# Delta rule's half of the output projection for all tiles in the lead; twelve row buffers, four diagonals

## What was changed

- **Delta rule's half ahead of time.** Once route 0 has made the scores of tile 0, TensorE makes x + (delta rule's half of the projection) for tiles 1 to 4 (`add_halves`: per tile and half of the columns one product of x with the identity and four with w_o). For that SP has loaded the four chunks of w_o and the x rows of the four tiles into the last four row buffers in attend 0 (`load_halves`). ScalarE copies each tile's half out of PSUM (`keep_half`: tiles 1 and 2 after the scores' copies, tiles 3 and 4 after the first exponential of the gates), SP writes it to a DRAM scratch (`store_halves`). GpSimd waits for these four stores before the gather that first uses those buffers (unit 8). From route 1 on the load of x reads the scratch instead, and the projection has only the four chunks with `mixA`: the ring has 16 chunks for tile 0 and 12 for each other tile.
- **Tile 0's own first half** is made in attend 0, one chunk after every second head (`project_first`), into the experts' PSUM tile, where route 0 goes on with the other four chunks.
- **Scratch and copies move.** The gates' trip goes from the keys stage to attend 0, behind `load_halves`; ring chunks 4 to 7 are loaded there too. The window copy goes to the start of the delta stage and is waited for at its end.
- **Buffers.** `mixG` is given up after route 0. Row buffers 11 -> 12 (so `AHEAD` 6 -> 7), diagonals 5 -> 4.

The core of the diff:

```diff
 def keys_stage(...):
-            sp.wait_ge(gate_ok, 1)
-            for t in range(DEC_SEQ):
-                sp.dma_start(scratch["gates"][t], S.gates[t:NSAMP:DEC_SEQ, TILES - 1, :]).then_inc(gate_out, 16)
-            sp.wait_ge(gate_out, 16 * DEC_SEQ)
-            ...                                  # 16 reads into gates_s
-            sp.dma_start(O["win_sample"][0, :, 0:WIN - DEC_SEQ], I["state_win_kv"][0, :, DEC_SEQ:WIN])...
 def attend_prompt_stage(...):                    # SP, m == 0
                 sp.dma_start(ex.keys[:, :, :].rearrange("p h n -> p (h n)"), I["peer_keysT"]).then_inc(ex.keys_in, 16)
+                ex.load_halves(sp)
+                ...                              # 4 gate writes, wait, 16 reads
+                ex.weights(sp, 2 * W_SLOTS)
                                                  # PE, head loop
+                if m == 0 and i % 2 == 0 and 2 <= i <= 2 * GH:
+                    ex.project_first(pe, i // 2 - 1)
-SLOTS, D_SLOTS = 11, 5
+SLOTS, D_SLOTS = 12, 4
 def pool(...):
+            if j == SLOTS - 4:
+                pool.wait_ge(self.half_out, 16 * (TILES - 1))
 def pe(...):                                     # first unit of tile 0
+                        pe.wait_ge(self.half_ok, TILES - 1)
+    def chunk(self, m, k):
+        return k if m == 0 else CHUNKS + (CHUNKS - GH) * (m - 1) + k - GH
+    def load_halves(self, sp):
+        for k in range(GH):
+            sp.dma_start(self.w_half[:, k, :], self.I["w_o"][0][k * P:(k + 1) * P, :]).then_inc(self.wh_in, 16)
+        for m in range(1, TILES):
+            sp.dma_start(self.x_half[0:ROWS[m], m - 1, :], self.rows(m)).then_inc(self.xh_in, 16)
+    def add_halves(self, pe):
+        pe.wait_ge(self.wh_in, 16 * GH)
+        pe.wait_ge(self.xh_in, 16 * (TILES - 1))
+        for m in range(1, TILES):
+            r = ROWS[m]
+            if m >= 2:
+                pe.wait_ge(self.half_ok, m - 1)
+            for part in range(2):
+                c = slice(part * 512, part * 512 + 512)
+                pe.matmul(self.out[0:r, part, :], self.S.ident[0:r, 0:r], self.x_half[0:r, m - 1, c],
+                          start=True, stop=False)
+                for k in range(GH):
+                    mm = pe.matmul(self.out[0:r, part, :], self.S.mixG[:, k, m * P:m * P + r], self.w_half[:, k, c],
+                                   start=False, stop=(k == GH - 1))
+            mm.then_inc(self.half_mm, 1)
+    def keep_half(self, act, m):
+        act.wait_ge(self.half_mm, m)
+        act.activation(self.x_half[0:r, m - 1, :], self.out[0:r, :, :].rearrange("p a b -> p (a b)"), ACT.Copy)\
+            .then_inc(self.half_ok, 1)
+    def store_halves(self, sp):
+        for m in range(1, TILES):
+            sp.wait_ge(self.half_ok, m)
+            sp.dma_start(self.half_dram[m - 1, 0:ROWS[m], :], self.x_half[0:ROWS[m], m - 1, :]).then_inc(self.half_out, 16)
 def route_stage(...):                            # SP
-            ex.weights(sp, CHUNKS * (m + 1) + W_SLOTS)
+            ex.weights(sp, ex.chunk(m + 1, GH) + W_SLOTS)
+            if m == 0:
+                ex.store_halves(sp)
+                sp.wait_ge(ex.half_out, 16 * (TILES - 1))
                                                  # PE, after the scores
+            if m == 0:
+                ex.add_halves(pe)
```

More of the change, by code:

```diff
@@ L618, in _ @@
                 .then_inc(stored, 16)
-            sp.wait_ge(stored, 16 * (2 * TILES + DEC_BATCH + 1))
+            sp.wait_ge(stored, 16 * (2 * TILES + DEC_BATCH + 2))
         @block.vector
@@ L1867, in route_stage @@
         val = a.sb("val", [P, 2 * heads, TOPK])
+        ones_row = val[0:1, :, :].rearrange("p i k -> p (i k)") if not sample else a.sb("row_one", [1, P])[:, :]
         where = a.sb("where", [P, 2 * heads, TOPK], U32)
@@ L1882, in route_stage @@
         hres, xn = ex.hres[0:r, par, :], ex.xn[0:r, par, :]
-        gain, row_one = big[0:1, D_MODEL:2 * D_MODEL], a.sb("row_one", [1, P])
+        gain, row_one = big[0:1, D_MODEL:2 * D_MODEL], ones_row
         gain_in, one_ok, gain_mm = a.sem("gain_in"), a.sem("one_ok"), a.sem("gain_mm")
         acc = [a.ps(f"acc{i}", [P, 512]) for i in range(2)]
+        mixed = [ex.out[:, i, :] for i in range(2)] if m == 0 else acc
         tp = [a.ps(f"tp{i}", [P, 4, P]) for i in range(2)]
@@ L1920, in project @@
             def project(out, lhsT, first, since, until):
-                for k in range(KD):
-                    c = CHUNKS * m + first + k
+                ks = range(GH if first == 0 else 0, KD)
+                for k in ks:
+                    c = ex.chunk(m, first + k)
                     pe.wait_ge(ex.ring_in[c % W_SLOTS], 16 * (c // W_SLOTS + 1))
@@ L1983, in _ @@
                 c = slice(part * 512, part * 512 + 512)
-                last = dve.tensor_tensor(hres[:, c], acc[part][0:r, :], hres[:, c], ALU.add)
+                last = dve.tensor_tensor(hres[:, c], mixed[part][0:r, :], hres[:, c], ALU.add)
             last.then_inc(h_ok, 1)
@@ L2097, in _ @@
                 act.activation(gate, gate, ACT.Exp).then_inc(exp_ok, 1)
+                if m == 0 and g == 0:
+                    ex.keep_half(act, 3)
+                    ex.keep_half(act, 4)
             ex.act(act, n1)
@@ L2238, in decoder_step @@
         mix(nc, whole, S)
+        first = whole.enter_context(ExitStack())
+        mix_first(nc, first, S)
         with ExitStack() as heads:
@@ L2249, in decoder_step @@
             shared_attend(nc, whole, S)
-            keys_stage(nc, I, O, S, scratch)
+            keys_stage(nc, I, O, S)
         ex = Experts(nc, whole, I, O, S)
+        ex.gates_dram, ex.half_dram = scratch["gates"], scratch["half"]
         n0 = 0
@@ L2257, in decoder_step @@
                 route_stage(nc, I, O, S, ex, m, n0, n1)
+                if m == 0:
+                    first.close()
             else:
```

82 lines of the change are left out of this document (52 added, 30 removed).

## The program it belongs to

```
xn   = rmsnorm(x);  h = xn @ w_in
o_g  = gated delta rule over h          # 4 heads x 128 = 512 columns per token
o_n  = compressed + selected + window attention over h   # 8 heads x 64 = 512 columns
hres = x + concat(o_g, o_n) @ w_o       # the output projection, 1024 x 1024
q    = rmsnorm(hres) @ w_q ; two top-16 lists per head, 8 heads -> 128 experts per token
y    = hres + sum over the 128 experts of  gate * gelu(xn . u[e]) * v[e]
```

## Where the time went without the edit

| | |
|---|---|
| median of 3 runs | 2246.5 us (2244.39 to 2252.52) |
| profiled execution | 2248.9 us, span 2247.2 us |
| busy share of the span | PE 71%, DVE 65%, ACT 22%, POOL 37% |
| TensorE's mean granted clock | 0.844 of full |
| DMA | 670.5 MB, mean 298 GB/s; the gathers' queue 587.24 MB |
| gathers | 544, 672.4 us of GpSimd to issue |

### Profiler output for the unedited kernel

The page is one execution under the profiler, slowest core; times in us unless marked ns, Lnnn a source line. Parts: engine busy times, 40 slices in busy tenths (PEclk is TensorE's granted clock), DMA queues, the critical chain, the costliest instruction groups (busy, mean ns, idle before and its releaser), DMA issues. The chain is left out here.

```text
span 2247.2 us, 19282 instructions
## 1 busy us (share of the span) xinstructions
PE 1601.4 (71%) x5404; PEld 837.9 (37%) x5404; DVE 1466.8 (65%) x3504; ACT 493.6 (22%) x1351; POOL 829.6 (37%) x733
## 2 busy tenths in 40 slices
PE   5999679667437687676677775767666666668767
PEld 3548569654213332243232342323323333322311
DVE  3224444342588769878689887699577676773854
ACT  1222332111115222242112440112111120211211
POOL 0001125120044444344334443334765647542442
PEclk9999779665769898888888997898778788887989
DMA  4201200024388999899999899999899999998997
GB/s 184 76 4 38 72 1 1 5 89 177 104 367 347 380 418 414 325 379 412 390 419 408 343 420 397 363 419 407 314 402 419 379 418 384 414 387 339 386 420 315
DMA packets 111985, 670.53 MB, mean 298 GB/s; under 512 B 13196, under 2 KB 18604, under 8 KB 42056
## 3 DMA queue, kind: packets, MB, share of 16 engines
q0 software_dynamic: 83456, 587.24, 64.8%
q1 hardware_dynamic: 28424, 82.07, 9.9%
HBM read 662.18 MB, written 10.59 MB: 299 GB/s over the span
## 5 line engine op out<-in xcount | busy, mean ns | idle before, releaser
L1711 POOL DMA_INDIRECT ex_uv<-in_peer_uv_dram,ex_pick x544 | 672.4, 1236 | 940.6 <-PE ex_out L1801 439.0
L1801 PE MATMUL ex_out<-ex_uv,ex_diag 128*128 128x512 f32 (+1 forms) x1404 | 773.1, 695 | 327.5 <-ACT ex_diag L1783 295.4
L1726 DVE CUSTOM_DVE_ANT_0 ex_uv<-ex_uv,ex_xn 128x1024 f32<-128x1024 f32 x544 | 657.3, 1220 | 171.2 <-DMA ex_uv<-in_peer_uv_dram,ex_pick 160.9
L1801 PEld LDWEIGHTS ex_out<-ex_uv,ex_diag 128*128 128x128 f32 (+1 forms) x1404 | 276.2, 210 | 761.0 <-ACT ex_diag L1783 469.2
L1745 DVE SCALAR_TENSOR_TENSOR ex_hres<-ex_uv,ex_w,ex_hres 128x1024 f32<-128x1024 f32 x193 | 246.4, 1277 | 0.0
L1771 ACT ACTIVATE ex_ge<-ex_dots 128x2 f32<-128x2 f32 x272 | 55.3, 203 | 821.4 <-DVE ex_dots L1726 821.2
L1783 ACT ACTIVATE ex_diag<-sc_ident,ex_w 128x128 f32<-128x128 f32 x319 | 124.5, 391 | 199.4 <-DVE ex_w L1736 199.2
L1926 PE MATMUL r_pq<-ex_ring,r_xnT 128*128 128x512 f32 (+1 forms) x160 | 84.9, 676 | 23.2 <-DMA ex_ring<-in_peer_wq_dram 12.6
L1164 POOL DMA_INDIRECT sa_region<-in_cache_rows_dram,sa_page_row x64 | 68.6, 1072 | 21.4 <-issue 19.2
L1926 PE MATMUL r_acc<-ex_ring,mx_mixA 128*128 128x512 f32 (+1 forms) x80 | 43.3, 686 | 44.4 <-DMA ex_ring<-in_w_o_dram 44.3
L398 PE MATMUL pj_acc<-sw_w_rest,sh_mixX 128*128 128x512 f32 (+3 forms) x160 | 64.5, 546 | 0.0
(11 more groups left out here) (452 smaller groups left out, 2120.2 us busy)
## 6 DMA issues: line engine op xcount, KB each, us to landing
ex_ring<-in_w_o_dram SPq DMA_DIRECT2D x40, 512.0 KB, 13.0
ex_ring<-in_peer_wq_dram SPq DMA_DIRECT2D x40, 512.0 KB, 7.7
ex_uv<-in_peer_uv_dram,ex_pick POOLq DMA_INDIRECT x544, 11.3
pj_w_conv<-in_w_in_dram SPq DMA_DIRECT2D x3, 2048.0 KB, 7.9
sw_w_rest<-in_w_in_dram SPq DMA_DIRECT2D x5, 912.0 KB, 16.9
as_win<-in_win_rows_dram SPq DMA_DIRECT2D x8, 512.0 KB, 8.0
out_dram<-in_state_win_kv_dram SPq DMA_DIRECT2D x1, 4064.0 KB
sg_cs<-in_w_in_dram SPq DMA_DIRECT2D x3, 912.0 KB, 9.8
```

The costliest lines, as they stand in the source:

```text
L1711: pool.indirect_dma_start(self.uv[:, j % SLOTS, :], None, self.I["peer_uv"], bass.IndirectOffsetOnAxis(self.pick[:, m % 2, k:k + 1], 0))\
L1726: dve.tensor_tensor_reduce(u, u, self.xn[:, m % 2, :], 1.0, 0.0, ALU.mult, ALU.add, self.dots[:, n // BATCH % 2, at:at + 1])\
L1801: mm = pe.matmul(self.out[0:r, half, :], self.diag[:, i % D_SLOTS, 0:r], self.uv[:, s, c:c + 512], start=(j == ours[0]), stop=(j == ours[-1]))
```

## Forecast, written ahead of the run

The prediction took the gathers' DMA bandwidth to bound the kernel from first to last gather. Terms -6.6 + 2 - 20 - 10 - 12 + 2 = -44.6 us gave 2248.9 - 44.6 - 2.4 = 2202 us, range 2172 to 2236.

## On the chip

The edit saved 2.8% of the run time.

The median went from 2248.72 us (2244.39 to 2252.52, 4 runs) to 2184.42 us (2181.03 to 2186.09, 4 runs): ratio 0.9723, 95% interval 0.9694 to 0.9752. Forecast were 2202 us (2172 to 2236) and a chance of 0.90 for faster. The profiled execution of the changed kernel took 2183.02 us, span 2181.2, so 65.9 us less than that of before.

A forecast was written before the change was run, and what follows sets the result against it.

The forecast's parts named there:

- Step 1: Lead, keys stage: moving the gates' round trip and window copy out removes VectorE's wait before attend 0, -11.6 us.
- Step 2: Lead: four chunks of tile 0 move from route 0 to attend 0, +12 us in attend 0, -7 in route 0.
- Step 3: Lead, before the first gathers: halves of tiles 1 to 4 fit TensorE's idle time; stores beside gathers cost +2 us.
- rival of the low clock: Lead: the halves of tiles 1 to 4 run at the low clock, delaying the gathers; 2240 us, chance 0.09.
- step 4: Ring, tiles 1 to 4: sixteen fewer chunk loads, 8.39 MB less in the DMA-bound stretch, -20.0 us.
- step 5: Ring, projections of routes 2 to 4: waits for late output weights go, shortening DMA dips, -10 us.
- Step 6: Twelve rows, one gather further ahead: 2.5 us at each of four stage starts and once in route 4, -12 us.
- Step 7: Four diagonals instead of five: ScalarE waits for VectorE's weights there, not TensorE, so only +2 us.
- the first rival: Four diagonals throttle: ScalarE stands at diagonals TensorE has not read; slower than before, 2270 us with half exposed; chance 0.06.
- nearly all dips go: Gather stretch: the freed ring and one row close about 47 of 52 us of dips, not 22; 2177 us, chance 0.14.
- Bytes are hidden: Routes: VectorE sets the pace of whole routes, so the saving from fewer ring bytes is lost; 2222 us, chance 0.15.

The follow-up runs named there:

- lead alone: Kernel before with only the window copy moved to the delta stage and the gates' trip moved to attend 0: ratio 0.9948 to the kernel before.
- bytes out of the way: Changed kernel plus sixteen unread 0.524 MB loads, four in attend 1 and four in each of routes 1 to 3 behind the ring's last load: ratio 0.9756.
- sixteen chunks: Changed kernel with the ring again carrying sixteen chunks for each of tiles 1 to 4, four of them only released without a matmul: ratio 0.9857.
- eleven rows: Changed kernel with eleven row buffers instead of twelve: ratio 0.9786 with four diagonals, 0.9774 with five.
- both diagonal runs: Changed kernel with eleven row buffers and five diagonals, ratio 0.9774; kernel before with four diagonals instead of five, nothing else, ratio 0.9987.
- bytes in the ring's way: Changed kernel plus four unread 0.524 MB loads at the start of each of routes 1 to 4, behind the load of the tile's rows: ratio 0.9856.
- first fill: Changed kernel plus unread matmuls in the delta rule's scan: behind each prompt tile, behind each piece of the sequences' state, and ahead of the last transposes: ratio 0.9705.
- second fill: Changed kernel plus unread matmuls in the delta rule's scan behind each prompt tile and ahead of the last transposes, none between the state's pieces: ratio 0.9669.

## Looking back

### Why the prediction came out as it did

| step | forecast | measured | from |
|---|---|---|---|
| 1 keys stage | -11.6 | -12 | lead alone |
| 2, 3 attend 0 and route 0 | +5, +2 | -2 | 173.3 us before, 171.6 after |
| 4 ring bytes | -20 | -10 (± 9) | bytes out of the way (another division below) |
| 5 ring waits | -10 | -23 (± 11) | sixteen chunks less bytes |
| 6 twelfth row | -12 | -15 to -19 | eleven rows |
| 7 four diagonals | +2 | 0 | both diagonal runs |
| sum | -44.6 | -62 to -66 | timed: -64 |

The measured sum meets the timed difference more closely than the intervals of its terms warrant. Of the 18 us by which the time fell short of the forecast, steps 2 and 3 give 9, the twelfth row 3 to 7, steps 4 and 5 together 3, the diagonals 2.

**Step 1** was right to a microsecond. The first profile shows only 8.1 us of it (514.73 to 506.58), because the scan ended 4 us later in it. The clock was about as low in both profiles from 404 to 444 us (0.55 and 0.51), and behind that lower in the changed kernel's, 0.84 for 0.93 (first the kernel before, then the changed one, columns of the earlier trace rows):

```profile
444.00:464.00 20.00, 18.80 (x155) 17.47 (x154) 2.83 (x9) 0.81 (x3) 0.00 (x0) 0.93 0.00 1
```

```profile
444.00:464.00 20.00, 18.80 (x142) 16.95 (x141) 1.71 (x5) 1.79 (x7) 0.00 (x0) 0.84 0.01 4
```

Without the run of the lead alone the 4 us would have read as a price of the window copy.

**Step 2** was mis-sized. It priced the four chunks at the low clock of attend 0, "+12", as if the work could not change the clock. The rows show 0.74 in place of 0.50. Attend 0 grew by less than the 10.8 us which the sixteen added instructions took in it, from 33.5 to 38.3 us (36.2 to 38.3 in the changed kernel's profiles), and route 0 shrank from 139.8 to 133.3, as forecast.

**Step 3** was right: 0.45 us a matmul, pauses of 1.11 us, the exponential right behind the second copy and 8.6 us ahead of the first gather (9.6 before), the ninth gather at 628.3, when the eight before it had transfers until 612.4 + 2 + 20 = 634. The rival of the low clock falls.

**Steps 4 and 5** were right together, 30 us forecast and 32 (± 10) measured. How the 32 divide depends on where the bytes stand, and that the prediction did not see: step 4 took the stretch for full, so that each byte costs its time wherever it is loaded. Out of the way the bytes cost half, since they partly fill pauses: with them the stretch moved 398 GB/s instead of 395, and the pauses of attend 1, in which four of the loads stand, are 2.4 us instead of 5.4 (table below). By this run step 4 was too large and step 5, at 10 us, too small.

The table divides the 32 in another way. With the loads ahead of the projection there are more pauses, not fewer: sixteen chunks show 70.9 us of them, 16 more than the changed kernel's first profile and 7 more than the highest of the four (64). What is left of the 32 for the bytes is then 16 to 25 us, near step 4's 20. The record does not choose between the two divisions.

Step 5 said "only the dips count" and took 10 of 17.2 us. The dips of the projections went as a whole, where I expected parts to stay. In the run with the bytes in the ring's way the stop of the gathers in route 4 came some 20 us behind the wait, so a wait can cost more than the dip beside it.

**Step 6** had the size nearly and the place wrong. It put 2.5 us at each of four stage starts. Added up over windows of 4 us, 1.01 less the DMA share, where that is above zero, gives these pauses (us):

| kernel | attend 1 | attend 2 | attend 3 | sample | routes 1 to 3 | route 4, end | all |
|---|---|---|---|---|---|---|---|
| before | 8.1 | 9.4 | 7.9 | 14.8 | 17.5 | 24.1 | 81.7 |
| eleven rows | 7.3 | 10.5 | 9.1 | 14.7 | 7.9 | 15.9 | 65.4 |
| after | 5.4 | 9.1 | 8.5 | 13.5 | 4.4 | 13.9 | 54.8 |
| sixteen chunks | 5.0 | 8.8 | 7.0 | 19.0 | 10.2 | 20.9 | 70.9 |
| bytes out of the way | 2.4 | 9.0 | 7.4 | 14.9 | 3.2 | 15.8 | 52.7 |

"After" is the changed kernel's first profile; by the same count its other profiles have 56 to 64 in all. The four starts together lose 5 us by the row, not 10, and even these 5 are less than that spread. The pauses in all account for 11 of the 19 us (8 on the mean of the four profiles). Where the rest lies, and what a row does there, was not shown.

**Step 7** and the first rival: ScalarE hardly ever waits for TensorE there (0.2 of 200.0 us of its idle time had another cause than VectorE), as argued.

Of the rivals, "nearly all dips go" was nearest in number (2177), for half of its reason: the projections' dips went, most of the stage starts' stayed, and half of the surplus came from the lead. "Bytes are hidden" came true for about half of step 4 in the run where nobody waits for them.

### What to carry to other kernels

In this kernel weights that an in-order engine must wait for cost more than the same bytes elsewhere: 8.4 MB were some 10 us beside the gathers and 32 us ahead of the projection. So fetch what the next stage needs first at the end of the last one, and price a removed load by who waits for it. Where the granted clock of a stage differs from one execution to the next, compare stretches that exclude it. Work added to a stage at the lower level may raise its clock, as in attend 0 (0.50 to 0.74): price it between the two levels.

### What the hardware showed unexpectedly

- The same instructions, with the second prompt tile of the scan begun at 402.6 to 404.5 us, ran at a granted clock of 0.50 to 0.91 in 404 to 444, and attend 0 of the changed kernel's delta stage then began anywhere from 490.9 to 506.6 (one more profile has 508.9, but its scan began 2 us later). It is not that stretch alone: at 0.50 to 0.52 there, attend 0 began at 501.9 to 506.6. This is probably a part of the spread of the timed runs: the changed kernel's went from 2164 to 2186, the first fill's beside them from 2172 to 2180.
- The granted clock fell to 0.50 at 448 to 480 us of the first fill, with TensorE busy all 32 us by the record (whose matmul ends are modelled):

```profile
448.00:480.00 32.00, 32.00 (x132) 28.63 (x132) 10.24 (x34) 0.04 (x1) 9.29 (x16) 0.50 0.01 4
```

The Trainium skill ("TensorE: Matmul & The Clock Gate", Part 1, What's actually happening) says that throttled is the default and activity releases it. The prompt tiles agree (0.51 to 1.00 by added work); the sequences' state does not, at full busy time in the record. Without the unread matmuls between its pieces it stood at 0.55 as well (second fill). What differs in its matmuls was not tried.
